# Summing the first norm's input on TensorE: x from its rounded halves times an identity, in place of a second load of x

## The chip, the cores and the metric

The kernel runs on the 8 cores of one Trainium2 chip. A core has TensorE (PE, matmuls), VectorE (DVE), ScalarE (ACT), GpSimd (POOL), a queue for transfers (SP, SyncE) and 16 DMA engines. On-chip data lie in SBUF (128 partitions); matmuls write to PSUM, which has 8 banks of 128 x 512 float32. The metric is the time on the device in microseconds, that of the slowest core.

## The reference

One decoder layer for 512 tokens of width 1024. Only its first third matters here:

```python
D_MODEL, SEQ, D_FF = 1024, 512, 2816
DEEPNORM_ALPHA = 2.0 ** 0.25          # DEPTH is 1

def layer_norm(x, g, b):
    mu = mean(x); var = mean((x - mu) ** 2)
    return (x - mu) * rsqrt(var + LN_EPS) * g + b

def swiglu_ffn(x, w_in, w_down):
    a, b = split(x @ w_in, 2)
    return (silu(a) * b) @ w_down

x = layer_norm(ALPHA * x + 0.5 * swiglu_ffn(x, ffn1_w_in, ffn1_w_down), ln1_g, ln1_b)   # the change is here
mix = hybrid_mixer(x, mem, ...)       # three attention branches with gates
x = layer_norm(ALPHA * x + mix, ln2_g, ln2_b)
x = layer_norm(ALPHA * x + 0.5 * swiglu_ffn(x, ffn2_w_in, ffn2_w_down), ln3_g, ln3_b)
```

## The kernel before

Every core computes the first feed-forward and its norm for all 512 tokens (rotated so that its own 64 come first), since keys and values need all of them; from the queries on it works on its own 64 tokens. The order of all work is written out by hand for each engine, with semaphores between them.

**The split products.** Up to the keys and values a float32 product is made of three matmuls on rounded halves: ScalarE rounds a block to the format fp32r (`hi`, line 651 or 667), VectorE or GpSimd subtracts to get the rest (`lo`, lines 930, 940 and 606), and PE adds hi x hi, hi x lo and lo x hi. The halves of x with features on partitions are `xhi` and `xlo` (8 chunks of 128 features by 512 tokens each); they are made at the start and are read by the up projection. Later products, on the core's own tokens, are plain float32.

**The first feed-forward.** The up projection (L1384) takes 22 steps of 128 hidden features; all but the first three are products of 128 x 256 whose results VectorE and ScalarE join. `hidden(f)` (L1029 on) multiplies silu(a) with b and with 0.5 into `h`. In the last step the third and fourth product of feature 21 are held back.

**The down projection** (`token_block`, L1436). For each of 22 blocks of weights, and for 4 tiles t of 128 tokens, six matmuls of 128 x 512 add to banks 2t and 2t+1; after it the eight banks hold 0.5 times the feed-forward in token order. It starts with blocks 0 and 1 for tiles 2 and 3, with the held products between them; then come tiles 0 and 1 of these blocks; from block 2 all tiles; the last four blocks go tile by tile, so that tile 0 is done first. GpSimd makes the low halves of its blocks but the first, which VectorE makes (`low(USED["dn1"])`), just before it joins the held products (`join_22`, L1022).

**The norm** (`norm(t)`, L1096 on). VectorE waits for the tile's banks and for `X[:, t]`, which SP loaded from x in token order (L592, 4 x 512 KB, among the loads of the down projection's weights), and computes r = ALPHA * X + bank (L1105), statistics of r in two halves (L1107, L1108), their merging (L1110), and after ScalarE's square root of var + LN_EPS (L770) the reciprocal (L1112) and two passes that subtract, multiply and add (L1113, L1115) into X. Its order is norm 0, norm 1, the low halves of tiles 0 and 1, norm 2, norm 3, the low halves of 2 and 3. PE turns the normed tile with eight 128 x 128 transposes (`turn_tile`, L1447): tiles 0 and 1 within the last down blocks, tile 2 after the projections `cq` and `mq` of the own tokens, tile 3 after the first gate block and the folds of q (L1495). ScalarE and VectorE split the turned tile into `x1hi` and `x1lo`.

**Loads.** SP issues all weight blocks in the order of use, each as soon as the block that held its place has been used (`w_used`, L564) or a stage has ended (L545: the whole down projection; L547: all tiles turned). X lies where `xhi` was.

The second feed-forward adds its input on PE in a similar way: the halves of ALPHA times x2, streamed 512 columns wide through `ident_r` (L1713; `ident_r` is cast at L1282).

Of the kernel before, what the change touches and what calls it, by code (L numbers as in the profile page):

```python
# [21 lines left out]
ALU = mybir.AluOpType  # L22
# [4 lines left out]
P = 128  # L27
# [168 lines left out]
def shape_constants():  # L196


    c = np.zeros((P, CONSTS), np.float32)
    c[:, 0:P] = np.eye(P)  # L200
    c[:, P:P + OWN] = np.concatenate([np.eye(OWN)] * (P // OWN))
    c[:, P + OWN:2 * P + OWN] = 1.0
    c[:, 2 * P + OWN:3 * P + OWN] = 0.5 * np.tile(np.eye(OWN), (2, 2))
    s = c[:, 3 * P + OWN:]
    half = ROPE // 2
    inv = (10000.0 ** (-np.arange(half, dtype=np.float64) / half)).astype(np.float32)
    s[NOPE:NOPE + half, 0] = inv
    s[NOPE + half:NOPE + ROPE, 0] = inv
    s[NOPE:NOPE + half, 1] = -1.0
    s[NOPE + half:NOPE + ROPE, 1] = 1.0  # L210
    s[:, 2] = LN_EPS
    s[:, 3] = RMS_EPS
    s[:, 4] = np.pi / 2
    return c


# [10 lines left out]
def layer_program(nc, xT, x, memT, positions, weights, consts, mask_in, seen_in, ones_in, gate_bias, q_norm, kv_norm,  # L227
                  forget_bias, ln1_g, ln1_b, ln2_g, ln2_b, ln3_g, ln3_b, out):
    with ExitStack() as ctx:
# [208 lines left out]
        p1_done, p3_done, p6_done, c11, c12, c22 = sem("p1_done"), sem("p3_done"), sem("p6_done"), sem("c11"), sem("c12"), sem("c22")  # L438
        w_hi, w_lo_pool, w_lo_vec, w_used = sem("w_hi"), sem("w_lo_pool"), sem("w_lo_vec"), sem("w_used")
        x_in = [sem(f"x_in{i}") for i in range(len(CHUNKS))]  # L440
        xt_in = [sem(f"xt_in{t}") for t in range(NT)]
        c_in, k_in, mem_in = sem("c_in"), sem("k_in"), sem("mem_in")
        ln1_in, ln2_in, ln3_in = sem("ln1_in"), sem("ln2_in"), sem("ln3_in")
        tab_in, f_rows, y_out = sem("tab_in"), sem("f_rows"), sem("y_out")
# [91 lines left out]
        def _(sp):  # L536
# [51 lines left out]
                    sp.wait_ge(w_used, FIRST)  # L588
                    sp.dma_start(pos[NOPE:QK_MLA, :], positions.partition_broadcast(ROPE)).then_inc(tab_in, 16)

            for t in range(NT):
                sp.dma_start(X[:, t, :], x[t * P:(t + 1) * P, :]).then_inc(xt_in[t], 16)  # L592
            for n in LOADS[late:]:
                load(n)
            sp.wait_ge(n3_v, 8)
# [4 lines left out]
        @blk.gpsimd  # L600
        def _(pool):
            nc.gpsimd.memset(zeros[:], 0.0).then_inc(zeroed, 1)
            for n in SPLIT[FIRST:]:
                if low_by_pool[n]:
                    pool.wait_ge(w_hi, highs[n])
                    nc.gpsimd.tensor_tensor(parts_of(n)[1][:], RAW[raw_place[n]][:], parts_of(n)[0][:].bitcast(F32),  # L606
                                            ALU.subtract).then_inc(w_lo_pool, 1)

            def by_halves(dst, src, s):

                for half, rows in enumerate((LOW, HIGH)):
                    pool.dma_start(dst[rows, :], src[half * NB:(half + 1) * NB].partition_broadcast(OWN)).then_inc(s, 16)

            pool.wait_ge(w_used, USED["dn1"])
            for i, br in enumerate(GATE_ORDER):
                if i == 2:
                    pool.wait_ge(w_used, last_of("dn1") + 1)
                by_halves(gates[:, i, :], gate_bias[br * D:(br + 1) * D], gb_in[i])

            pool.wait_ge(w_used, K_LAST)  # L620
            pool.dma_start(Kfox[NOPE + 1:NOPE + 2, :, :], ones_in[None]).then_inc(f_rows, 16)
            pool.dma_start(Qfox[NOPE:NOPE + 1, :, :], ones_in[None, :, 0:OWN]).then_inc(f_rows, 16)
            pool.wait_ge(rot, 4)
            pool.wait_ge(w_used, USED["uK0"])
            pool.dma_start(Kmla[NOPE:QK_MLA, :, :],
                           kf[NOPE:QK_MLA, :].unsqueeze(1).broadcast_to([ROPE, HEADS, S])).then_inc(k_rope, 16)
            pool.wait_ge(fg_v, 4)
            pool.dma_start(Kfox[NOPE:NOPE + 1, :, :], fneg[0:HEADS, :]).then_inc(f_rows, 16)
            pool.dma_start(Qfox[NOPE + 1:NOPE + 2, :, :], fsum[0:HEADS, 0:OWN]).then_inc(f_rows, 16)
            pool.wait_ge(rot, 8)  # L630
            by_halves(ln2[0], ln2_g, ln2_in)
            by_halves(ln2[1], ln2_b, ln2_in)
            pool.wait_ge(w_used, USED["a0"])
            by_halves(ln3[0], ln3_g, ln3_in)
            by_halves(ln3[1], ln3_b, ln3_in)
# [3 lines left out]
        def _(act):  # L639
# [127 lines left out]

            def deviation(q, src_sem, count, done):
                act.wait_ge(src_sem, count)
                nc.scalar.activation(rstd[0:q, 0:1], mvar[0:q, 1:2], ACT.Sqrt, bias=small[0:q, 2:3]).then_inc(done, 1)  # L770

            def turn_high(t):
                act.wait_ge(t_done, t + 1)
# [147 lines left out]
        def _(dve):  # L921
# [107 lines left out]
            def hidden(f):  # L1029
                dve.wait_ge(silu_done, f + 1)  # L1030
                if f < PLAIN:
                    dve.wait_ge(w_used, USED[f"up{f}"] + 2)
                    nc.vector.scalar_tensor_tensor(h[:, f, :], silu[:, f % 2, :], 0.5, ps[:, 2 * (f % 2) + 1, :],
                                                   ALU.mult, ALU.mult).then_inc(h_done, 1)
                else:
                    dve.wait_ge(w_used, USED[f"pb{f}"] + 1)
                    nc.vector.scalar_tensor_tensor(h[:, f, HALF[0]], silu[:, f % 2, HALF[0]], 0.5, zone(Z_AB[f % 2]),
                                                   ALU.mult, ALU.mult)
                    nc.vector.scalar_tensor_tensor(h[:, f, HALF[1]], silu[:, f % 2, HALF[1]], 0.5, h[:, f, HALF[1]],
                                                   ALU.mult, ALU.mult).then_inc(h_done, 1)  # L1040

            for i, (k, k_end) in enumerate(CHUNKS):
# [13 lines left out]
            for f in range(PLAIN, NF):  # L1056
# [27 lines left out]
                elif f > MEM_AFTER + 8 and f - MEM_AFTER - 9 < RING:  # L1084
                    hidden_rest(f - MEM_AFTER - 9)
            low(USED["dn1"])
            join_22(NF - 1)
            join_12(NF - 1)
            hidden(NF - 1)
# [4 lines left out]
            def norm(t):  # L1094
# [3 lines left out]
                    dve.wait_ge(y_done, t + 1)  # L1098
                else:
                    dve.wait_ge(w_used, last_of("dn1") + 1)  # L1100
                dve.wait_ge(xt_in[t], 16)
                dve.wait_ge(ln1_in, 32)
                if t:
                    dve.wait_ge(ln_v, 6 * t)
                nc.vector.scalar_tensor_tensor(r, X[:, t, :], ALPHA, y, ALU.mult, ALU.add).then_inc(ln_v, 1)  # L1105
                dve.wait_ge(ln_v, 6 * t + 1)
                nc.vector.bn_stats(stats[:, 0, :], r[:, 0:NB])  # L1107
                nc.vector.bn_stats(stats[:, 1, :], r[:, NB:D]).then_inc(ln_v, 1)  # L1108
                dve.wait_ge(ln_v, 6 * t + 2)
                nc.vector.bn_aggr(mvar, moments[:, 0:12]).then_inc(ln_v, 1)  # L1110
                dve.wait_ge(ln_sd, t + 1)
                nc.vector.reciprocal(rstd[:, 0:1], rstd[:, 0:1]).then_inc(ln_v, 1)  # L1112
                nc.vector.scalar_tensor_tensor(r, r, mvar[:, 0:1], lng[:], ALU.subtract, ALU.mult).then_inc(ln_v, 1)  # L1113
                dve.wait_ge(ln_v, 6 * t + 5)
                nc.vector.scalar_tensor_tensor(X[:, t, :], r, rstd[:, 0:1], lnb[:], ALU.mult, ALU.add).then_inc(ln_v, 1)  # L1115

# [183 lines left out]
        def _(pe):  # L1300
# [136 lines left out]
            def token_block(n, f, t, start, stop):  # L1437
                for i, (hp, w) in enumerate(passes((hhi, hlo), parts_of(n))):
                    for half in range(2):
                        ins = mm(ps[:, 2 * t + half, :], hp[:, f % RING, t * P:(t + 1) * P],  # L1440
                                 w[:, half * NB:(half + 1) * NB], start=start and i == 0, stop=stop and i == 2)
                return ins

            def turn_tile(t):
# [3 lines left out]
                                              X[:, t, k * P:(k + 1) * P], ident)  # L1448
                ins.then_inc(t_done, 1)

            pe.wait_ge(mem_ev, 6)
            for f in range(2):
                pe.wait_ge(hs_lo, f + 1)
                wait_low(pe, USED["dn1"] + f)
                for t in (2, 3):
                    token_block(USED["dn1"] + f, f, t, f == 0, False)
                if f == 0:
                    third_product(NF - 1)
                    fourth_product(NF - 1)
            pe.wait_ge(h_done, NF)  # L1460
            for f in range(NF - RING):
                n = USED["dn1"] + f
                if f >= 2:
                    pe.wait_ge(hs_lo, f + 1)
                    wait_low(pe, n)
                for t in (0, 1) if f < 2 else range(NT):
                    ins = token_block(n, f, t, f == 0, False)
                ins.then_inc(w_used, 1)
            pe.wait_ge(c_in, 16)
            for t in range(NT):  # L1470
# [355 lines left out]
```

## Time and profile before

| | |
|---|---|
| two timed runs | 618.90 and 632.12 us, median 625.51 |
| profiled execution | 617.88 us |
| its span on the eight cores | 610.9 to 616.3 us |
| core shown | core 1, 616.3 us |
| mean granted PE clock of the cores | 0.986 to 0.994 |
| read from HBM | 118.96 MB |

The page describes one profiled execution on the slowest core. From its chain that ended last:

```profile
PE 90%; DMA 4%; DVE 2%; issue 2%; ACT 1%; POOL 0%; DVEq 0%; ACTq 0%; POOLq 0%
PE ps L1384 31%; PE ps L1440 19%; PE ps L1313 14%; PE ps L1331 13%; PE ps L1580 4%; DMA raw_p<-weights 3%; PE ps L1370 2%; PE ps L1341 2%; PE ps L1608 1%; PE ps L1557 1%; PE ps L1565 1%; DMA raw_first<-weights 1%; PE ps L1618 1%; PE ps L1649 1%; PE ps L1447 1%
```

How to read it: the first line says that 90% of the chain of work that leads to the end is PE's, the second splits it by line of the kernel: 31% is the up projection (L1384), 19% the down projection (L1440). "out<-in" names the tiles an instruction writes and reads, `ps` is PSUM. In all rows times are microseconds from the span's start unless marked ns; PEld is PE's load of the stationary operand, written as an engine of its own. A plain float32 matmul is recorded as two (or an even number of) matmuls, one of fp32r as one.

### The profile page before, as it was taken

Reading aid. Unit: us, or ns where it says so; the run is one execution under the profiler, and the core shown is the slowest. Engines: PE = TensorE matmul, PEld = TensorE weight load, DVE = VectorE, ACT = ScalarE, POOL = GpSimd, SP = SyncE. Lnnn points to the kernel's source line nnn. Section 1 sums busy time; section 2 is a strip of 40 time slices with the busy share of each in tenths; the row PEclk is TensorE's granted clock in tenths of the full one; section 3 lists DMA queues with packets and bytes.
Section 4 is the critical chain, followed back from the end, with each engine's and each line's share of the span. In section 5 each row is a group of like instructions: output and inputs, shape, how many; then the busy total and the mean of one; then the engine's idle time right before and its main releaser. Section 6 shows DMA issues by size and latency. Waiting matters only on the chain.

```text
span 616.3 us, 10331 instructions; the slowest of 8 cores (610.9 to 616.3 us)
## 1 busy us (share of the span) xinstructions
PE 595.6 (97%) x3619; PEld 461.9 (75%) x3619; DVE 311.6 (51%) x459; ACT 238.0 (39%) x357; POOL 61.4 (10%) x45
## 2 busy tenths in 40 slices
PE   7999999999999999999999999998999999979994
PEld 5889999999999999988888876484655775423431
DVE  3888977788789887411111148635644244020001
ACT  4546455545465645453222312316336322111010
POOL 0000000000000000354444430000010000010000
PEclk8999999999999999999999999999899999989998
DMA  8782243434233324299931323998688996999994
GB/s 216 253 280 75 71 137 104 137 104 137 70 109 98 122 86 138 69 285 341 314 117 35 102 69 102 298 334 284 171 240 250 331 339 235 306 313 329 340 311 165
DMA packets 38369, 120.43 MB, mean 195 GB/s; under 512 B 4784, under 2 KB 8512, under 8 KB 38320
## 3 DMA queue, kind: packets, MB, share of 16 engines
q1 hardware_dynamic: 36240, 116.72, 59.9%
q0 software_dynamic: 944, 2.40, 1.8%
q10 hardware_dynamic: 1136, 0.66, 0.4%
q8 instruction: 30, 0.49, 0.3%
q14 instruction: 19, 0.16, 0.1%
HBM read 118.96 MB, written 0.26 MB: 193 GB/s over the span
## 4 chain that ended last, share of the span: by engine, by line
PE 90%; DMA 4%; DVE 2%; issue 2%; ACT 1%; POOL 0%; DVEq 0%; ACTq 0%; POOLq 0%
PE ps L1384 31%; PE ps L1440 19%; PE ps L1313 14%; PE ps L1331 13%; PE ps L1580 4%; DMA raw_p<-weights 3%; PE ps L1370 2%; PE ps L1341 2%; PE ps L1608 1%; PE ps L1557 1%; PE ps L1565 1%; DMA raw_first<-weights 1%; PE ps L1618 1%; PE ps L1649 1%; PE ps L1447 1%
## 5 line engine op out<-in xcount | busy, mean ns | idle before, releaser
L1384 PE MATMUL ps<-T_hi,whi 128*128 128x256 f32 x304 | 86.0, 283 | 0.0
L1384 PE MATMUL ps<-T_lo,whi 128*128 128x256 f32 x304 | 86.0, 283 | 0.0
L651 ACT ACTIVATE whi<-raw_s 128x1024 fp32r<-128x1024 f32 x57 | 60.1, 1058 | 33.9 <-PE ps L1384 23.0
L1384 PE MATMUL ps<-xhi,whi 128*128 128x256 f32 x228 | 64.6, 283 | 0.2 <-DVE h L1022 0.2
L1384 PE MATMUL ps<-xlo,whi 128*128 128x256 f32 x228 | 64.5, 283 | 0.0
L1384 PE MATMUL ps<-xhi,wlo_s 128*128 128x256 f32 x216 | 61.1, 283 | 0.0
L930 DVE TENSOR_TENSOR wlo_s<-raw_s,whi 128x1024 fp32r<-128x1024 f32 x46 | 56.1, 1223 | 9.8 <-ACT whi L651 8.2
L1384 PEld LDWEIGHTS ps<-T_hi,whi 128*128 128x128 f32 x304 | 58.4, 192 | 0.0
L1384 PEld LDWEIGHTS ps<-T_lo,whi 128*128 128x128 f32 x304 | 58.4, 192 | 0.0
L940 DVE TENSOR_TENSOR hlo<-h,hhi 128x512 fp32r<-128x512 f32 x22 | 16.0, 728 | 82.6 <-ACT hhi L667 82.6
L1440 PE MATMUL ps<-whi,hhi 128*128 128x512 f32 x176 | 54.6, 391 | 0.7 <-DVE wlo_s L930 0.4
L606 POOL TENSOR_TENSOR wlo_s<-raw_s,whi 128x1024 fp32r<-128x1024 f32 x11 | 26.9, 2460 | 279.8 <-ACT whi L651 279.8
L1440 PE MATMUL ps<-whi,hlo 128*128 128x512 f32 x176 | 54.2, 389 | 0.0
L1384 PEld LDWEIGHTS ps<-xhi,whi 128*128 128x128 f32 x228 | 43.7, 192 | 0.7 <-issue 0.4
L1384 PEld LDWEIGHTS ps<-xlo,whi 128*128 128x128 f32 x228 | 43.7, 192 | 0.2
L1384 PE MATMUL ps<-T_hi,wlo_r 128*128 128x256 f32 x152 | 43.0, 283 | 0.0
L1384 PEld LDWEIGHTS ps<-xhi,wlo_s 128*128 128x128 f32 x216 | 41.4, 192 | 0.0
L667 ACT ACTIVATE hhi<-h 128x512 fp32r<-128x512 f32 x22 | 13.9, 631 | 64.0 <-PE ps L1440 64.0
L1440 PEld LDWEIGHTS ps<-whi,hhi 128*128 128x128 f32 x176 | 32.7, 188 | 7.7 <-issue 1.2
L1440 PEld LDWEIGHTS ps<-whi,hlo 128*128 128x128 f32 x176 | 33.0, 188 | 6.9
L1440 PE MATMUL ps<-wlo_s,hhi 128*128 128x512 f32 x96 | 29.6, 390 | 0.0
L1384 PEld LDWEIGHTS ps<-T_hi,wlo_r 128*128 128x128 f32 x152 | 29.2, 192 | 0.0
(365 smaller groups left out, 1177.5 us busy)
## 6 DMA issues: line engine op xcount, KB each, us to landing
raw_s<-weights SPq DMA_DIRECT2D x77, 512.0 KB, 5.7
raw_e<-weights SPq DMA_DIRECT2D x28, 512.0 KB, 13.3
raw_r<-weights SPq DMA_DIRECT2D x26, 512.0 KB, 13.9
raw_a<-weights SPq DMA_DIRECT2D x14, 512.0 KB, 14.6
raw_x<-weights SPq DMA_DIRECT2D x13, 512.0 KB, 12.3
raw_q<-weights SPq DMA_DIRECT2D x13, 512.0 KB, 10.4
raw_h<-weights SPq DMA_DIRECT2D x8, 512.0 KB, 4.8
raw_a<-weights SPq DMA_DIRECT2D x7, 384.0 KB, 14.6
```

The lines of the kernel that those rows point to most:

```text
L606: nc.gpsimd.tensor_tensor(parts_of(n)[1][:], RAW[raw_place[n]][:], parts_of(n)[0][:].bitcast(F32), ALU.subtract).then_inc(w_lo_pool, 1)
L651: nc.scalar.activation(parts_of(n)[0][:], RAW[raw_place[n]][:], ACT.Copy).then_inc(w_hi, 1)
L667: return nc.scalar.activation(dst, src, ACT.Copy)
L930: nc.vector.tensor_tensor(parts_of(n)[1][:], RAW[raw_place[n]][:], parts_of(n)[0][:].bitcast(F32), ALU.subtract).then_inc(w_lo_vec, 1)
L940: return nc.vector.tensor_tensor(dst, src, hi.bitcast(F32), ALU.subtract)
L1313: ins = mm(ps[:, bank, 0:width], weights_of(w, P)[:, k, :], xp[:, k, :], start=k == 0 and i == 0, stop=k == KD - 1 and i == 2)
L1331: ins = mm(ps[rows, bank, 0:width], lhs[:, k, :], raw_of(n)[:, half * width:(half + 1) * width], start=fresh and k == 0, stop=k == (chunks ...
L1341: ins = mm(ps[rows, bank, 0:width], lhs[:, 2 * i + half, :], raw_of(n)[:, half * width:(half + 1) * width], start=i == 0, stop=i == len(ns ...
L1370: ins = mm(ps[:, 6 + kb, :], mp[:, 2 * j + k, kb * P:(kb + 1) * P], weights_of(w, NB)[:, k, :], start=j == 0 and k == 0 and i == 0, stop=j ...
L1384: ins = mm(zone(bank), w_k, xp[:, k, :], start=fresh and k == 0 and i == 0, stop=k == KD // 2 - 1 and i == 2, skip_group_check=not fresh)
L1440: ins = mm(ps[:, 2 * t + half, :], hp[:, f % RING, t * P:(t + 1) * P], w[:, half * NB:(half + 1) * NB], start=start and i == 0, stop=stop ...
L1580: ins = mm(ps[:, BANK[f"fv{t}"], :], xp[:, 2 * j + kk, t * P:(t + 1) * P], weights_of(w, NB)[:, kk, :], start=j == 0 and kk == 0 and i == ...
```

## The change

The input of the first norm is summed in PSUM. Before the down projection of tiles 2 and 3, and again before that of tiles 0 and 1, PE multiplies the chunks of `xhi` and `xlo` (stationary, 128 features x 128 tokens) with a 128 x 128 identity in fp32r (streamed), which turns them into token order and adds the halves: per tile 8 chunks x 2 halves, 64 matmuls of 128 columns in all. The down blocks add to these banks and no longer start them. To make the sum x + (0.5 / ALPHA) * ffn, `hidden` scales with 0.5 / ALPHA; the norm is the same if LN_EPS becomes LN_EPS / ALPHA^2, which is a new constant. VectorE casts the identity between the low half of the first down block and the join. The norm loses its first operation and reads the bank; SP no longer loads X. GpSimd's loads of the gate bias, which lie over `xlo`, wait for the end of the additions.

```diff
             for t in range(NT):
-                sp.dma_start(X[:, t, :], x[t * P:(t + 1) * P, :]).then_inc(xt_in[t], 16)
...
-            pool.wait_ge(w_used, USED["dn1"])
+            pool.wait_ge(x_added, 1)
...
-                nc.scalar.activation(rstd[0:q, 0:1], mvar[0:q, 1:2], ACT.Sqrt, bias=small[0:q, 2:3]).then_inc(done, 1)
+                nc.scalar.activation(rstd[0:q, 0:1], mvar[0:q, 1:2], ACT.Sqrt, bias=small[0:q, 5:6]).then_inc(done, 1)
...
-                    nc.vector.scalar_tensor_tensor(h[:, f, :], silu[:, f % 2, :], 0.5, ps[:, 2 * (f % 2) + 1, :],
+                    nc.vector.scalar_tensor_tensor(h[:, f, :], silu[:, f % 2, :], 0.5 / ALPHA, ps[:, 2 * (f % 2) + 1, :],
...
             low(USED["dn1"])
+            dve.wait_ge(c_in, 16)
+            nc.vector.tensor_copy(ident_r[:], ident).then_inc(ident_done, 1)
             join_22(NF - 1)
...
-                dve.wait_ge(xt_in[t], 16)
...
-                nc.vector.scalar_tensor_tensor(r, X[:, t, :], ALPHA, y, ALU.mult, ALU.add).then_inc(ln_v, 1)
-                dve.wait_ge(ln_v, 6 * t + 1)
-                nc.vector.bn_stats(stats[:, 0, :], r[:, 0:NB])
-                nc.vector.bn_stats(stats[:, 1, :], r[:, NB:D]).then_inc(ln_v, 1)
+                nc.vector.bn_stats(stats[:, 0, :], y[:, 0:NB])
+                nc.vector.bn_stats(stats[:, 1, :], y[:, NB:D]).then_inc(ln_v, 2)
...
-                nc.vector.scalar_tensor_tensor(r, r, mvar[:, 0:1], lng[:], ALU.subtract, ALU.mult).then_inc(ln_v, 1)
+                nc.vector.scalar_tensor_tensor(r, y, mvar[:, 0:1], lng[:], ALU.subtract, ALU.mult).then_inc(ln_v, 1)
...
+            def add_x(t):
+
+                for half in range(2):
+                    for k in range(4):
+                        for i, part in enumerate((xhi, xlo)):
+                            ins = mm(ps[:, 2 * t + half, k * P:(k + 1) * P], part[:, 4 * half + k, t * P:(t + 1) * P],
+                                     ident_r[:], start=k == 0 and i == 0, stop=False, skip_group_check=True)
+                return ins
+
             pe.wait_ge(mem_ev, 6)
+            pe.wait_ge(ident_done, 1)
+            for t in (2, 3):
+                add_x(t)
             for f in range(2):
                 pe.wait_ge(hs_lo, f + 1)
                 wait_low(pe, USED["dn1"] + f)
                 for t in (2, 3):
-                    token_block(USED["dn1"] + f, f, t, f == 0, False)
+                    token_block(USED["dn1"] + f, f, t, False, False)
...
             pe.wait_ge(h_done, NF)
+            add_x(0)
+            add_x(1).then_inc(x_added, 1)
```

The order on PE where the down projection begins, before. `T_hi`, `T_lo` and `wlo_d` belong to the last up product, L1440 is the down projection with `hhi` and `hlo` stationary, and the L1384 rows at the end are the held product:

```order
L1384 MATMUL ps<-T_hi,whi_232 128x256
L1384 MATMUL ps<-T_lo,whi_232 128x256
L1384 MATMUL ps<-T_hi,wlo_d_230 128x256
L1440 MATMUL ps<-whi_234,hhi 128x512 x2
L1440 MATMUL ps<-wlo_s_184,hhi 128x512 x2
L1440 MATMUL ps<-whi_234,hlo 128x512 x2
```

The same place on PE of the changed kernel, where line 1455 is the addition of x (32 rows that alternate between the halves; two ends are shown) and L1438 the down projection:

```order
L1382 MATMUL ps<-T_hi,wlo_d_230 128x256
L1455 MATMUL ps<-ident_r,xhi 128x128
L1455 MATMUL ps<-ident_r,xlo 128x128
...
L1438 MATMUL ps<-whi_234,hhi 128x512 x2
L1438 MATMUL ps<-wlo_s_184,hhi 128x512 x2
L1438 MATMUL ps<-whi_234,hlo 128x512 x2
```

The 32 additions stand between the last up product and the first down block; 32 more stand in the same way between the part of block 1 for tiles 2 and 3 and the part of block 0 for tiles 0 and 1.

The order on VectorE at the same place and then at the first norm, before:

```order
L930 TENSOR_TENSOR wlo_s_184<-raw_s_140,whi_234 128x1024
L1022 TENSOR_TENSOR h<-U_out,ps 128x256
...
L940 TENSOR_TENSOR hlo<-h,hhi 128x512 x18
L1105 SCALAR_TENSOR_TENSOR res<-X,ps 128x1024
L1107 BN_STATS moments<-res 128x6
L1108 BN_STATS moments<-res 128x6
```

And of the changed kernel:

```order
L929 TENSOR_TENSOR wlo_s_184<-raw_s_140,whi_234 128x1024
L1087 CAST ident_r<-cst 128x128
L1021 TENSOR_TENSOR h<-U_out,ps 128x256
...
L939 TENSOR_TENSOR hlo<-h,hhi 128x512 x18
L1105 BN_STATS moments<-ps 128x6
L1106 BN_STATS moments<-ps 128x6
```

The cast stands between the low half of the first down block and the join, and the sum with X is gone from the head of each norm.

## Rows read from the trace of the kernel before

**Rows 1.** The page's first part: busy us, share of the span, instructions.

```profile
PE 595.6 (97%) x3619; PEld 461.9 (75%) x3619; DVE 311.6 (51%) x459; ACT 238.0 (39%) x357; POOL 61.4 (10%) x45
```

**Rows 2.** The chain of waits in order of time: start, us, what.

```profile
163.62 87.85 PE ps L1384 x732
...
260.61 95.24 PE ps L1440 x420
...
370.00 0.88 PE ps L1447 x8
...
589.22 18.64 DMA raw_p<-weights
```

**Rows 3.** Busy us by stage, then granted clock, DMA share, GB/s.

```profile
262.00:290.00 28.00, 28.00 (x125) 23.18 (x125) 4.27 (x5) 10.92 (x14) 14.77 (x6) 1.00 0.99 309
356.00:380.00 24.00, 23.72 (x114) 19.26 (x114) 15.35 (x19) 4.54 (x7) 4.53 (x5) 1.00 0.25 66
380.00:400.00 20.00, 20.00 (x116) 8.42 (x117) 13.89 (x18) 6.60 (x10) 1.03 (x2) 1.00 0.91 275
590.00:616.30 26.30, 18.23 (x81) 5.47 (x79) 2.87 (x8) 2.27 (x4) 0.00 (x0) 0.93 0.67 224
```

**Rows 4.** What PE waited for, 250 to 400 us: total, times, longest.

```profile
PE ps L1440 <- DVE wlo_s L930: 0.4, 1, 0.4
PE ps L1440 <- POOL wlo_s L606: 0.3, 1, 0.3
```

**Rows 5.** Timeline of norms (VectorE) and turns (PE): start, us, engine, line.

```profile
362.06 1.22 DVE L1105 SCALAR_TENSOR_TENSOR res<-X,ps 128x1024 f32<-128x1024 f32 x1 [4.70 <-PE ps L1440]
363.38 0.69 DVE L1107 BATCH_NORM_STATS2 moments<-res 128x6 f32<-128x512 f32 x1
...
366.94 1.28 DVE L1115 SCALAR_TENSOR_TENSOR X<-res,moments,lnb 128x1024 f32<-128x1024 f32 x1
...
369.84 1.03 PE L1447 MATMUL ps<-cst,X 128*128 128x128 f32 x8
...
370.63 0.71 PE L1440 MATMUL ps<-whi,hhi 128*128 128x512 f32 x2
...
373.20 1.28 DVE L1115 SCALAR_TENSOR_TENSOR X<-res,moments,lnb 128x1024 f32<-128x1024 f32 x1
...
374.36 0.62 PE L1440 MATMUL ps<-whi,hlo 128*128 128x512 f32 x2
...
374.81 1.03 PE L1447 MATMUL ps<-cst,X 128*128 128x128 f32 x8
...
389.68 1.28 DVE L1115 SCALAR_TENSOR_TENSOR X<-res,moments,lnb 128x1024 f32<-128x1024 f32 x1 [0.46 <-DVE res L1113]
...
391.12 1.09 PE L1447 MATMUL ps<-cst,X 128*128 128x128 f32 x8
```

**Rows 6.** DMA issues (KB, us to landing), and waits of the SP queue.

```profile
X<-x SPq DMA_DIRECT2D x4, 512.0 KB, 15.7
...
SPq L564 <- PE ps L1440: 18.7, 1, 18.7
...
SPq L545 <- PE ps L1440: 4.6, 1, 4.6
```

**Rows 7.** VectorE's cast of the identity, and its timeline at the first down block.

```profile
L1282 DVE CAST ident_r<-cst x1: 217/217/217, 544.9 to 544.9; 128x128 fp32r<-128x128 f32 x1
...
253.37 1.22 DVE L930 TENSOR_TENSOR wlo_s<-raw_s,whi 128x1024 fp32r<-128x1024 f32 x1
...
254.97 0.42 DVE L1022 TENSOR_TENSOR h<-U_out,ps 128x256 f32<-128x256 f32 x1 [0.38 <-ACT U_out L667]
```

**Rows 8.** Timeline of plain float32 matmuls of 128 by 128 by 128.

```profile
531.02 0.39 PE L1671 MATMUL ps<-cst,branch 128*128 128x128 f32 x2
...
531.91 0.39 PE L1671 MATMUL ps<-cst,branch 128*128 128x128 f32 x2
```

More of the change, by code:

```diff
@@ L213, in shape_constants @@
     s[:, 4] = np.pi / 2
+    s[:, 5] = LN_EPS / ALPHA ** 2
     return c
@@ L440, in layer_program @@
         x_in = [sem(f"x_in{i}") for i in range(len(CHUNKS))]
-        xt_in = [sem(f"xt_in{t}") for t in range(NT)]
+        x_added, ident_done = sem("x_added"), sem("ident_done")
         c_in, k_in, mem_in = sem("c_in"), sem("k_in"), sem("mem_in")
@@ L589, in _ @@
                     sp.dma_start(pos[NOPE:QK_MLA, :], positions.partition_broadcast(ROPE)).then_inc(tab_in, 16)
-            for t in range(NT):
-                sp.dma_start(X[:, t, :], x[t * P:(t + 1) * P, :]).then_inc(xt_in[t], 16)
             for n in LOADS[late:]:
@@ L1036, in hidden @@
                     dve.wait_ge(w_used, USED[f"pb{f}"] + 1)
-                    nc.vector.scalar_tensor_tensor(h[:, f, HALF[0]], silu[:, f % 2, HALF[0]], 0.5, zone(Z_AB[f % 2]),
+                    nc.vector.scalar_tensor_tensor(h[:, f, HALF[0]], silu[:, f % 2, HALF[0]], 0.5 / ALPHA, zone(Z_AB[f % 2]),
                                                    ALU.mult, ALU.mult)
-                    nc.vector.scalar_tensor_tensor(h[:, f, HALF[1]], silu[:, f % 2, HALF[1]], 0.5, h[:, f, HALF[1]],
+                    nc.vector.scalar_tensor_tensor(h[:, f, HALF[1]], silu[:, f % 2, HALF[1]], 0.5 / ALPHA, h[:, f, HALF[1]],
                                                    ALU.mult, ALU.mult).then_inc(h_done, 1)
@@ L1440, in token_block @@
                         ins = mm(ps[:, 2 * t + half, :], hp[:, f % RING, t * P:(t + 1) * P],
-                                 w[:, half * NB:(half + 1) * NB], start=start and i == 0, stop=stop and i == 2)
+                                 w[:, half * NB:(half + 1) * NB], start=start and i == 0, stop=stop and i == 2,
+                                 skip_group_check=True)
                 return ins
@@ L1466, in _ @@
                 for t in (0, 1) if f < 2 else range(NT):
-                    ins = token_block(n, f, t, f == 0, False)
+                    ins = token_block(n, f, t, False, False)
                 ins.then_inc(w_used, 1)
```

## Prediction

> **What bounds the kernel now.** I read four views in this order. First the page's busy times [rows 1]: TensorE (PE) is busy 97% of the span, VectorE 51%, so an edit that gives work to PE and takes it from VectorE moves work towards the fuller engine. Second the chain of waits over the stretch of the change [rows 2]: from 260.61 us on it is one piece of 420 down-projection matmuls, and the turn of x at 370.00 stands in it as PE work too. Third the table by stage [rows 3]: between 262 and 290 us PE shows no idle time (28.00 of 28.00), between 356 and 380 it lacks 0.28, between 380 and 400 nothing; its clock is granted in full (1.00, which is 2.4 GHz). Busy time flatters PE, since pipelined matmuls overlap, so the spacing in the chain is the measure below. Fourth what PE waits for between 250 and 400 us [rows 4]: 0.4 us for the low half of the first down block, by VectorE, and 0.3 us for one by GpSimd. It waits for no norm and for no transfer there. So in this stretch time is the number of matmuls times their spacing.
>
> **What the change removes.** (a) On VectorE, per tile of 128 tokens, the sum of X and the bank. It starts at 362.06 and the statistics start at 363.38 [rows 5], so the chain of one norm shortens by 1.32 us, that of four by 5.3. The other operations keep their sizes; statistics and the next pass now read the bank. What is that worth to PE? The first norm writes X until 366.94 + 1.28 = 368.22, PE turns it at 369.84: 1.6 us early already. The second ends at 373.20 + 1.28 = 374.48 and its turn begins at 374.81. The matmul pair before began at 374.36, and two at 0.227 each end their turn at 374.81, so PE comes no later than without the norm. The third stands further ahead of its turn, since the query projection of this core lies between. The fourth ends at 389.68 + 1.28 = 390.96, and its turn starts at 391.12; that is tight, but PE's waits [rows 4] name no norm. A norm that is 1.3 to 2.6 us earlier therefore meets a PE that isn't there yet. I take a gain of 0, at most 0.2.
>
> (b) The four loads of X, 512 KB each [rows 6]. They are issued while the DMA engines are 0.99 busy (262 to 290 us [rows 3]), so the weights behind them land earlier. But PE waited for none of these weights, and by 356 to 380 the share has fallen to 0.25: the queue waits for blocks to be used (18.7 us at one wait for a down-projection matmul [rows 6]). Worth 0. Were weights ever late there, up to 2.1 MB at 309 GB/s, 6.8 us, could come back; rows 4 exclude it.
>
> **What it adds.** (c) On VectorE one cast of the identity ahead of the join. The same cast takes 217 ns at the second feed-forward [rows 7]. It sits behind the low half [rows 7] for which PE already waits, so it lengthens the 0.4 us wait by about 0.2. Behind it in VectorE's queue stands the join of the last up product, which started at 254.97 after ScalarE; the low half ended at 253.37 + 1.22 = 254.59, so the cast fits into that idle 0.38 and nobody is late for it.
>
> (d) On PE 64 matmuls: 4 tiles, 8 chunks of features, 2 halves. Each loads 128 columns of x and streams 128 columns of identity, in the single-pass format of the other split products. The first 32 stand ahead of the first down block, the other 32 between the parts of blocks 0 and 1. No engine is short of work for them and PE has no idle time to hide them, so all count. The price is the question, as no matmul of this format in the kernel streams under 256 columns. Bounds from the nearest rows:
> - Below: 732 with 256 columns take 87.85 us, 120 ns each; 420 with 512 take 95.24, 227 each [rows 2]. That is 107 ns for 256 columns and a fixed 13; continued to 128 columns it gives 67 ns, if nothing but the stream counts.
> - Near: a turn of x is the same shape, 128 stationary columns, 128 streamed, one record each. PE goes from the first turn matmul at 369.84 to the next down matmul at 370.63 [rows 5]: 8 in 0.79 us, 99 ns each. In the chain the group costs 0.88 [rows 2], so some 0.09 for the change of kind.
> - Above: ordinary float32, also 128 by 128 by 128, comes as two records and starts one every 0.2225 us (from 531.02 to 531.91 in four steps [rows 8]).
>
> I take the turn's 99 ns, the only row with one record and this shape. 67 would be reached only if a load of 128 columns fits under 53 ns of streaming, and the turns speak against that. Sum: 64 x 0.099 = 6.3, two groups at 0.09 = 0.2, cast 0.2, norms 0: **+6.7 us**.
>
> The Trainium skill bears on the price ("TensorE: Matmul & The Clock Gate"). Its section "Back-to-back issue gap" has a stream of weight loads and matmuls at about 81 ns each for 128 columns; an estimate by that is 64 x 81 ns = 5.2 us. Its section "LDWEIGHTS (loading the stationary operand)" makes a load take columns divided by 1.2 GHz, 107 ns here; if loads set the pace the estimate is 6.8 us. Both speak against the change in the same way: cutting the stream to 128 columns doesn't cut the cost in proportion. No row of before has this shape in this format.
>
> **Does the delay reach the end?** The last stretch is paced by transfers: the chain ends in 18.64 us of a weight block [rows 2], so a late PE could be absorbed there. But these transfers are themselves held by used blocks. At the end of the down projection the DMA share is 0.25, and the queue waits 4.6 us for its last matmul [rows 6] before the next burst (0.91 from 380 us). The delay lies ahead of that point, so bursts and PE shift together. I pass on all of it.
>
> The sum is made against the profiled execution, 617.88 us with a span of 616.3. That lies just under the lower of the two runs shown (618.9) and 1.2% under their median, 625.51, which the other (632.12) pulls up. 617.88 + 6.7 = 624.6.
>
> **The rivals.**
> 1. A streamed identity of 128 columns is charged like ordinary float32. For it: the same shape there costs 222 ns, and no row shows the single-pass format below 256 columns. Against: that price belongs to two records with two slow passes, and the added ones are one record. Time: 64 x 0.2225 = 14.2, and 0.4, so 632.5, slower by 2.4%. It decides from (12.4 - 0.4) / 64 = 188 ns upwards. Chance 0.15.
> 2. Loads hide under the stream and the price is 67 ns: 4.3 + 0.4, so 622.6. Against: the turns. Chance 0.15.
> 3. The change doesn't lengthen the kernel, because the transfer-paced tail absorbs the delay: 618 to 619. For it: the 18.64 us of DMA in the chain and PE busy only 18.23 of the last 26.3 us [rows 3]. Against: the low DMA share before 380. Chance 0.08.
> 4. PE does wait behind the norms in a way that the records hide, and the shorter norm pays back: each of four turns at most 1.32, so 5.3; 619.3 at best. Faster by over 2% isn't reachable by it. Chance 0.04.
> The forecast itself (95 to 115 ns, all passed on; 624.3 to 625.6): 0.58.
>
> **How the numbers follow.** About 2% is what a measurement of this kernel can tell from no change, 12.4 us here. Slower by more is rival 1, 0.15. Faster by more would need 12 us out of a stretch where PE waits 0.7 us: 0.01. The rest, 0.84, is within. The range goes from rival 3 (619) to rival 1 with half a microsecond of spread (633).
>
> **What the profile after would show.** Right: 32 matmuls of line 1455 at once and 32 more some 10 us later, starting one every 0.1 us; the norm's first operation is the statistics on the bank; turns preceded by norms that ended over 1 us earlier; every event after 380 us later by 6 to 7 us; the DMA bursts too. The price is wrong if the spacing of those 64 is under 0.08 or over 0.12. The pass-on is wrong if the down projection ends 6 to 7 us later and the span does not. The zero for the norms is wrong if a piece of chain between 360 and 400 us is shorter by more than 0.3 us. The zero for the loads is wrong if PE's small wait for GpSimd's low half moves.

## The result: slower by 2.0%, and the profile after

| | before | after |
|---|---|---|
| median of all timed runs | 625.81 us | 632.59 us |
| ratio | 1 | 1.0204, interval 1.0186 to 1.0223 |
| profiled execution | 617.88 us | 631.02 us |
| its slowest core (core 1 in both) | 616.3 us | 629.5 us |

The medians are over all runs, also those in which the cores of a die had a lower granted clock than the others; the ratio and the single times given with the experiments leave these out, but the ratios of experiments 1 to 3 compare runs in which both kernels had cores at 0.96 to 0.97. The interval lies above 1 as a whole, so the change is a loss; it reaches to both sides of 2%, so whether the loss is over 2% stays open. The forecast was +6.7 us in the profiled execution; +13.1 came. The page's first part, as [rows 1]:

```profile
PE 605.4 (96%) x3683; PEld 472.7 (75%) x3683; DVE 309.2 (49%) x456; ACT 238.2 (38%) x357; POOL 61.3 (10%) x45
```

PE has the 64 matmuls more that the change adds (3683 - 3619) and 9.8 us more of busy time; 3.4 us of the span's +13.2 are then no work of PE. The chain of waits of the same core tells where it is, in order of time (start, us, what); it answers to [rows 2]:

```profile
164.65 87.85 PE ps L1382 x732
...
255.62 2.30 DVE ident_r L1087
...
258.05 7.06 PE ps L1455 x32
265.11 4.17 PE ps L1438 x12
...
272.15 2.75 PE ps L1438 x12
274.90 3.52 PE ps L1455 x32
...
385.18 0.87 PE ps L1446 x8
```

Three things differ from what was foreseen. A cast of the identity stands in the chain for 2.30 us, though [rows 7] has it at 217 ns. The first 32 additions take 7.06 us (221 ns each) on this core, the second 32 take 3.52 (110 ns each). And the 12 matmuls of the first down block take 4.17 us, where the next 12 take 2.75. The rows of the two casts (ns, least, median, most, then when):

```profile
L1087 DVE CAST ident_r<-cst x1: 2373/2373/2373, 255.5 to 255.5; 128x128 fp32r<-128x128 f32 x1
L1280 DVE CAST ident_r<-cst x1: 216/216/216, 557.3 to 557.3; 128x128 fp32r<-128x128 f32 x1
```

And what PE waited for, where [rows 4] had VectorE's low half (total, times, longest):

```profile
PE ps L1455 <- DVE ident_r L1087: 2.7, 1, 2.7
PE ps L1438 <- POOL wlo_s L605: 0.3, 1, 0.3
```

The same cast of the same data takes eleven times as long at its new place; on the eight cores it took 2366 to 2377 ns. The timeline shows its neighbours, VectorE's and GpSimd's (start, us, engine, line, operation):

```profile
255.53 2.37 DVE L1087 CAST ident_r<-cst 128x128 fp32r<-128x128 f32 x1
...
255.24 4.90 POOL L605 TENSOR_TENSOR wlo_s<-raw_s,whi 128x1024 fp32r<-128x1024 f32 x2 [253.86 <-ACT whi L650]
```

GpSimd starts the first of two subtractions at 255.24, 0.29 us ahead of the cast. Two take 4.90, one 2.45, so the first ends near 257.69; the cast ends at 257.90, which is that plus the 0.22 us that it takes alone. The cast looks as if it waits for the end of GpSimd's instruction. And the table by stretch (PE, PEld, DVE, ACT, POOL busy, then granted clock, DMA share, GB/s):

```profile
253.00:255.00 2.00, 2.00 (x19) 2.00 (x18) 2.00 (x4) 1.62 (x2) 0.00 (x0) 1.00 0.62 209
255.00:258.00 3.00, 0.36 (x4) 0.15 (x2) 3.00 (x3) 1.41 (x3) 2.76 (x2) 0.95 0.09 36
258.00:261.00 3.00, 2.95 (x14) 2.98 (x15) 0.23 (x1) 0.00 (x0) 2.14 (x1) 0.50 0.02 5
261.00:265.00 4.00, 4.00 (x21) 4.00 (x20) 0.00 (x0) 0.00 (x0) 0.00 (x0) 0.50 0.00 0
265.00:269.30 4.30, 4.30 (x15) 3.44 (x15) 0.00 (x0) 0.00 (x0) 0.00 (x0) 0.66 0.00 0
```

PE works without a gap to 255, is busy 0.36 of the next 3 us, and then has a granted clock of 0.50 (1.2 GHz) up to 265 and for part of the 4.3 us after that. On all eight cores PE waits 2.7 us for the cast and its clock falls, but not at the same moment: the first 32 additions take 5.45 to 7.06 us and the first down block behind them 3.94 to 5.18, together 9.76 to 11.41. On core 2, the one with 5.45, PE starts the additions at 256.45 and is at the full clock up to 258. In the kernel before, the clock stood at 1.00 here, as [rows 3] have it from 262 us on and this row of its core 7 for the 12 us ahead of that:

```profile
250.00:262.00 12.00, 11.60 (x77) 10.53 (x76) 4.63 (x8) 6.27 (x9) 5.00 (x2) 1.00 0.23 73
```

The norms did what was said: VectorE's rows of the first norm, and PE's of its turn, against [rows 5]:

```profile
377.17 0.70 DVE L1105 BATCH_NORM_STATS2 moments<-ps 128x6 f32<-128x512 f32 x1 [4.63 <-PE ps L1438]
...
380.73 1.28 DVE L1113 SCALAR_TENSOR_TENSOR X<-res,moments,lnb 128x1024 f32<-128x1024 f32 x1
...
385.02 1.03 PE L1446 MATMUL ps<-cst,X 128*128 128x128 f32 x8
```

X is complete at 380.73 + 1.28 = 382.01, 3.0 us ahead of its turn, where it was 1.6 us ahead before. PE's turn piece is 0.87 us, where it was 0.88.

### The profile page after: what moved, and what is told of

Read it like the earlier page. It is cut to its first block, busy times and chain, and to the rows that moved or that the text cites. A ratio compares the mean times of both kernels' runs of the same rounds, so it can differ in the third digit from the quotient of the medians.

```text
span 629.5 us, 10446 instructions; the slowest of 8 cores (624.2 to 629.5 us)
## 1 busy us (share of the span) xinstructions
PE 605.4 (96%) x3683; PEld 472.7 (75%) x3683; DVE 309.2 (49%) x456; ACT 238.2 (38%) x357; POOL 61.3 (10%) x45
## 4 chain that ended last, share of the span: by engine, by line
PE 83%; SPq 5%; DMA 4%; DVE 3%; issue 2%; ACT 1%; POOL 0%; DVEq 0%; ACTq 0%; POOLq 0%
PE ps L1382 30%; PE ps L1438 19%; PE ps L1311 13%; PE ps L1329 7%; SPq L566 5%; PE ps L1593 4%; DMA raw_p<-weights 3%; PE ps L1368 2%; PE ps L1455 2%; DMA raw_first<-weights 2%; PE ps L1339 2%; PE ps L1621 1%; PE ps L1570 1%; PE ps L1578 1%; PE ps L1631 1%
## 5 line engine op out<-in xcount | busy, mean ns | idle before, releaser
L1438 PE MATMUL ps<-whi,hhi 128*128 128x512 f32 x176 | 55.3, 395 | 0.3 <-POOL wlo_s L605 0.3
L1438 PE MATMUL ps<-whi,hlo 128*128 128x512 f32 x176 | 54.7, 392 | 0.0
L666 ACT ACTIVATE hhi<-h 128x512 fp32r<-128x512 f32 x22 | 13.9, 630 | 67.6 <-PE ps L1438 67.6
L1438 PEld LDWEIGHTS ps<-whi,hlo 128*128 128x128 f32 x176 | 33.3, 189 | 7.1
L1438 PEld LDWEIGHTS ps<-whi,hhi 128*128 128x128 f32 x176 | 33.1, 191 | 7.2 <-issue 0.7
L1438 PE MATMUL ps<-wlo_s,hhi 128*128 128x512 f32 x96 | 30.1, 395 | 0.0
```

The lines of the kernel that those rows point to most:

```text
L666: return nc.scalar.activation(dst, src, ACT.Copy)
```

## Experiments

**How they are compared.** Each takes one core of a profiled execution, of those with a mean granted clock of 0.98 or more. Its chain gives the time from the start of the 732 up-projection matmuls (in some chains they stand with the next 24, as 756) to the first piece of 24 matmuls of the keys (L1313 before, L1311 after). Everything that the change touches on PE lies between. The rows for core 7 of the kernel before, with the first down block between them:

```profile
162.85 87.85 PE ps L1384 x732
...
253.97 2.97 PE ps L1440 x12
...
398.43 5.66 PE ps L1313 x24
```

and for core 7 of the changed kernel, with what lies at the change:

```profile
163.06 87.85 PE ps L1382 x732
...
254.03 2.30 DVE ident_r L1087
...
256.46 7.06 PE ps L1455 x32
263.52 3.94 PE ps L1438 x12
...
412.62 5.66 PE ps L1311 x24
```

| kernel | start, key block | path us | against before |
|---|---|---|---|
| before | 162.85, 398.43 | 235.58 | 0 |
| after | 163.06, 412.62 | 249.56 | +13.98 |
| cast early | 163.17, 405.37 | 242.20 | +6.62 |
| GpSimd after the cast | 163.11, 406.10 | 242.99 | +7.41 |
| cast on ScalarE | 163.04, 406.12 | 243.08 | +7.50 |
| wait kept warm | 162.82, 407.94 | 245.12 | +9.54 |
| block first | 163.19, 406.05 | 242.86 | +7.28 |
| no additions | 163.14, 398.74 | 235.60 | +0.02 |
| high halves only | 163.35, 401.98 | 238.63 | +3.05 |
| before, with the cast | 163.26, 398.88 | 235.62 | +0.04 |

The path hardly depends on the core: on all eight it is 235.56 to 235.60 us in the kernel before, and within 0.06 us of the row above in the other kernels but two. The changed kernel has 248.31 (core 2) to 249.97, as its clock falls earlier or later, so +13.98 is core 7's and +12.7 to +14.4 that of the eight. The cast on ScalarE has one core that stands out (see there).

The theory after the first look (A): the cast is slow because GpSimd's instruction runs beside it; PE's wait for it is long enough for the clock to fall to its lower level, and the additions and the block behind them then run at that clock. Rivals: B, the cast is slow for a reason of its own at that place (its first use, its input); C, the first group of additions is slow by itself, whatever PE did before.

**1. The cast early,** in the up projection's step 9, far from any work of GpSimd.

```diff
                 elif 9 <= f < 12:
+                    if f == 9:
+                        dve.wait_ge(c_in, 16)
+                        nc.vector.tensor_copy(ident_r[:], ident).then_inc(ident_done, 1)
                     rotary_angles(f - 9)
...
             low(USED["dn1"])
-            dve.wait_ge(c_in, 16)
-            nc.vector.tensor_copy(ident_r[:], ident).then_inc(ident_done, 1)
```

> The changed kernel with one edit: VectorE casts the identity at up step 9, some 150 us before it is needed. Theory A (the cast took 2.37 us since GpSimd's first low half was running on the SBUF path the two engines share; PE stood idle over 3 us for it, and its clock fell to half): here GpSimd is idle when the cast runs, so it takes 0.22 us; PE starts the additions within 0.5 us of the last up product at a granted clock of 1.00; both groups of 32 take 3.5 us (110 ns each, as the second group did); the time is 7 to 8 us under the changed kernel and 6.5 to 7.5 us over the one before: ratio to before 1.010 to 1.012. Theory B (the first cast of its kind is slow wherever it stands, by code or constants that have to come): the cast takes 2.3 us here too, though hidden. Theory C (the first group is slow of itself, 220 ns a matmul, and the clock is no cause): the first group still takes 7 us and the time falls by 3 us only, ratio 1.015.

Measured: ratio to the kernel before 1.0120 (1.0096 to 1.0144), and on the path +6.62. The cast's row, core 7:

```profile
L1084 DVE CAST ident_r<-cst x1: 220/220/220, 121.6 to 121.6; 128x128 fp32r<-128x128 f32 x1
```

And the chain there:

```profile
253.88 3.52 PE ps L1456 x32
257.41 2.81 PE ps L1439 x12
...
265.84 3.52 PE ps L1456 x32
```

First use or not, the cast takes 220 ns here, and both groups take 3.52. C falls: the first group is as fast as the second when PE comes to it from work. What is left is the price of the additions, 7.04, less the 0.4 us wait for the low half [rows 4], which they now fill: 6.64, and 6.62 is on the path. (PE starts them 90.71 us into the path, 253.88 - 163.17, where it started the first down block at 91.12 before, 253.97 - 162.85.)

**2. The cast where it was, GpSimd later.** GpSimd's next low half waits for the cast.

```diff
             for n in SPLIT[FIRST:]:
                 if low_by_pool[n]:
+                    if n == USED["dn1"] + 1:
+                        pool.wait_ge(ident_done, 1)
                     pool.wait_ge(w_hi, highs[n])
```

> The changed kernel with one edit: the cast stays where it is, and GpSimd's first low half (block 1 of the down projection) waits for the cast to be done. Theory A: the cast takes 0.22 us, the additions start about 0.3 us after the low half of block 0, the clock stays at 1.00, the first group takes 3.5 us; GpSimd's two low halves come about 0.6 us later, which nobody waits for. Ratio to before 1.011 to 1.013. Theory B: the cast keeps its 2.37 us, now GpSimd starts 2.9 us later, and the ratio stays at 1.020.

Measured: ratio 1.0124 (1.0104 to 1.0144), path +7.41. The cast and GpSimd in the timeline of core 6:

```profile
254.00 0.22 DVE L1089 CAST ident_r<-cst 128x128 fp32r<-128x128 f32 x1
...
254.44 4.72 POOL L607 TENSOR_TENSOR wlo_s<-raw_s,whi 128x1024 fp32r<-128x1024 f32 x2 [253.06 <-DVE ident_r L1089]
```

The chain there:

```profile
254.36 3.76 PE ps L1457 x32
258.13 2.82 PE ps L1440 x12
```

The same instruction, with the same input, behind the same instruction on its own engine: 0.22 us. Only GpSimd's start was moved. That leaves nothing of B. This kernel does what the prediction had reckoned with: a short cast behind the low half, and PE on the additions 91.25 us into the path (254.36 - 163.11), 0.5 us later than with the cast early. The first group takes 3.76 here, 0.24 more than with no wait in front of it. The +7.41 is what stands against the forecast of +6.7.

The Trainium skill has the rule for it ("SBUF — State Buffer", section "Who interferes with whom"): VectorE and GpSimd share a pair of SBUF ports, a copy or a cast on VectorE can take it, and whoever issues first keeps it for its whole instruction while "the other **fully blocks** (not throttle)". These runs agree, with 2373 ns against 216 to 221. The same section says that a VectorE instruction with two inputs in SBUF meets GpSimd's reads as well. The kernel before had rows that show it, and the prediction didn't read them (VectorE, then GpSimd, core 1):

```profile
266.91 0.69 DVE L940 TENSOR_TENSOR hlo<-h,hhi 128x512 fp32r<-128x512 f32 x1 [5.43 <-ACT hhi L667]
269.63 1.23 DVE L940 TENSOR_TENSOR hlo<-h,hhi 128x512 fp32r<-128x512 f32 x1 [2.03 <-ACT hhi L667]
275.07 0.96 DVE L940 TENSOR_TENSOR hlo<-h,hhi 128x512 fp32r<-128x512 f32 x1 [4.21 <-ACT hhi L667]
...
267.90 7.58 POOL L606 TENSOR_TENSOR wlo_s<-raw_s,whi 128x1024 fp32r<-128x1024 f32 x3 [8.70 <-ACT whi L651]
```

One operation took 0.69 us alone and 1.23 and 0.96 while GpSimd's three ran, from 267.90 to 275.48.

**3. The cast on ScalarE,** ahead of its copy of the third product, with VectorE's taken out.

```diff
+                if f == NF - 1:
+                    act.wait_ge(c_in, 16)
+                    copy(ident_r[:], ident).then_inc(ident_done, 1)
                 copy(U3s[:], zone(Z_AB[f % 2])).then_inc(u3_out, 1)
```

> The changed kernel with one edit: ScalarE casts the identity, ahead of its copy of the last third product, while GpSimd's low half runs. Theory A (only VectorE shares the path with GpSimd): the cast takes under 0.35 us beside the running GpSimd operation; PE starts within 1 us of the last up product; clock 1.00; ratio to before 1.011 to 1.013. If what held the cast were SBUF as a whole at that moment, ScalarE's would take 2 us as well and the ratio stay at 1.020.

Measured: ratio 1.0258, but with an interval from 1.0143 to 1.0374, too wide for a verdict on the time. Core 6, first the cast:

```profile
L666 ACT ACTIVATE ident_r<-cst x1: 309/309/309, 254.0 to 254.0; 128x128 fp32r<-128x128 f32 x1
```

GpSimd at that time, in the timeline:

```profile
253.63 4.94 POOL L605 TENSOR_TENSOR wlo_s<-raw_s,whi 128x1024 fp32r<-128x1024 f32 x2 [252.26 <-ACT whi L650]
```

Beside GpSimd's work, ScalarE's cast takes 309 ns (309 to 311 on the eight cores), so a block of 2 us doesn't reach ScalarE, and this path (+7.50) is that of the second experiment. Seven cores agree on it (+7.49 to +7.52). On core 2, whose mean granted clock was 0.963, the first group took 4.67 us and the block 5.08 behind the same short wait, and the path was +10.69; what took its clock there isn't known.

**4. The slow cast, with PE kept at work.** PE runs 24 matmuls for nothing, into a bank that the additions then open anew, before it waits.

```diff
             pe.wait_ge(mem_ev, 6)
+            for _ in range(24):
+                mm(ps[:, 4, 0:P], xhi[:, 0, 0:P], xlo[:, 0, 0:P], start=True, stop=True)
             pe.wait_ge(ident_done, 1)
```

> The changed kernel with one addition: before PE waits for the cast it runs 24 matmuls of 128 columns on xhi and xlo whose result is cleared by the additions (work that the kernel doesn't need). The cast still takes 2.37 us and the additions still start some 3.6 us after the last up product. If the half clock comes from PE's idle time (theory A), the clock stays at 1.00, the first group takes 3.5 us instead of 7.06 and the twelve down matmuls behind it 2.8 instead of 4.2: 4.5 to 5 us under the changed kernel, ratio to before 1.012 to 1.014. If the first group is slow by itself (theory C), nothing changes: 1.020.

Measured: one time, 625.68, with none of the kernel before to hold it against. The path, core 2: +9.54. The cast:

```profile
L1087 DVE CAST ident_r<-cst x1: 2399/2399/2399, 253.7 to 253.7; 128x128 fp32r<-128x128 f32 x1
```

The chain:

```profile
253.53 2.63 PE ps L1461 x24
256.25 3.76 PE ps L1455 x32
260.01 2.80 PE ps L1438 x12
```

PE starts the additions 93.43 us after the start of the path, as in the changed kernel (256.46 - 163.06 = 93.40), so it comes as late. But it comes from work, and the group takes 3.76 instead of 7.06 and the block 2.80 instead of 3.94. These 3.30 + 1.14 = 4.44 us are the whole difference of the two paths (13.98 - 9.54). On the eight cores the path is 245.11 to 245.16 here and 248.31 to 249.97 in the changed kernel, so the clock is worth 3.2 to 4.8 us. It splits the loss in two: the wait, and the clock that the wait takes away.

**5. No additions.** x is left out of the norm; the cast is early. The rest of the change stays: no load of X, the short norm.

```diff
-            for t in (2, 3):
-                add_x(t)
...
-            add_x(0)
-            add_x(1).then_inc(x_added, 1)
```

> The run with the early cast, without the 64 matmuls that add x (so the norm is that of the feed-forward alone, the output leaves x out): shorter norms, no loads of X, the identity cast early. It measures what the change gives back. Theory A (nothing: PE waits for no norm and for none of the weights behind X): PE's path from the last up product to the first key block as before within 0.2 us, the time as before within 0.3%. Rival (the shorter norm or the 2.1 MB less pay): up to 5 us, 0.8%, faster than before.

Measured: +0.02 on the path; one time, 618.86, beside 618.84 and 619.93 of the kernel before (one run against two, so no interval). The path is as long as before to 0.02 us: what the change removes is worth nothing there.

**6. High halves only.** 32 additions instead of 64, the low half of x left out of the norm; the cast is early.

```diff
-                        for i, part in enumerate((xhi, xlo)):
+                        for i, part in enumerate((xhi,)):
```

> The run with the early cast, with only the high half of x added: 32 matmuls in place of 64 (x enters the norm rounded). If each costs its spacing in the trace, 110 ns: 3.5 us under the run with the early cast, 3.1 us (0.5%) over the one before. If part of the cost is fixed per group, or hidden, less than 3.5 us comes back.

Measured: two groups of 16 at 1.74 us, 109 ns each, and +3.05 on the path; one time, 623.05. That is 2 x 1.74 - 0.4 = 3.08. With experiments 5 and 1, the path is 0, 32 and 64 additions long by +0.02, +3.05 and +6.62: from 32 on the price is the count times 110 ns, less 0.4.

**7. The block first.** The first down block opens the banks, and the additions of tiles 2 and 3 follow it. The cast stays slow.

```diff
                 for t in (2, 3):
-                    token_block(USED["dn1"] + f, f, t, False, False)
+                    token_block(USED["dn1"] + f, f, t, f == 0, False)
                 if f == 0:
+                    pe.wait_ge(ident_done, 1)
+                    for t in (2, 3):
+                        add_x(t, False)
```

> The changed kernel with the cast where it is, beside GpSimd's low half, but for tiles 2 and 3 the twelve down matmuls of block 0 come first on PE and start the banks; the 32 additions follow, then the held product. The cast still takes 2.3 to 2.4 us; it ends some 3.3 us after PE's last up product, while PE has 0.4 us of waiting and 2.8 us of matmuls, so at most 0.3 us of idle time are left and the clock stays at 1.00. Theory A: as the early cast, 6.5 to 7.3 us over before (1.010 to 1.012).

Measured: path +7.28; one time, 628.53, set by a core that has lost 2.3 us more in the stage behind (see "Passing on" below). The cast in the timeline of core 4:

```profile
254.07 2.43 DVE L1087 CAST ident_r<-cst 128x128 fp32r<-128x128 f32 x1
```

The chain there:

```profile
254.30 2.99 PE ps L1438 x12
257.29 3.52 PE ps L1455 x32
```

The cast takes 2.43 us, and PE has 2.99 us of work in the meantime and waits only its old 0.4. The additions cost 7.04 and the path no more than that and the 0.24 us that are spread over several pieces. So the slow cast alone costs next to nothing; its place in front of an idle PE does.

**8. The kernel before, with the cast alone** where the change put it, read by nobody for now.

```diff
             low(USED["dn1"])
+            dve.wait_ge(c_in, 16)
+            nc.vector.tensor_copy(ident_r[:], ident)
```

> The kernel before with the cast added at the changed kernel's place, its result unused there and waited for by nobody. Theory A: the cast takes 2.3 to 2.4 us again and holds the join of the last up product behind it on VectorE by about 2 us; PE reaches the held third product 3.0 us after its first down matmul and may wait up to 0.5 us there; its clock stays at 1.00. The time is that of before within 0.6 us. If a held VectorE instruction by itself costs PE its clock, 4 us or more are lost.

Measured: 619.45 and 619.48, beside 618.84 and 619.93; path +0.04. The timeline of core 4, VectorE and GpSimd:

```profile
254.15 2.43 DVE L1088 CAST ident_r<-cst 128x128 fp32r<-128x128 f32 x1
256.50 0.41 DVE L1022 TENSOR_TENSOR h<-U_out,ps 128x256 f32<-128x256 f32 x1
...
253.85 5.00 POOL L606 TENSOR_TENSOR wlo_s<-raw_s,whi 128x1024 fp32r<-128x1024 f32 x2 [252.48 <-ACT whi L651]
```

The cast is slow in the old kernel too. Behind it the join starts 93.24 us into the path (256.50 - 163.26) instead of 91.35 ([rows 7] less [rows 2], 254.97 - 163.62). The prediction had the join not delayed; it is delayed by 1.9 us, and nobody is late for it.

No kernel tried beats the one before. Experiment 5 says why none of this form can: nothing comes in to pay for the 64 matmuls.

## Why the prediction was wrong

The sum was +6.7 us; on the path there are +13.98, of which the profiled span shows 13.2.

**The cast (c): the step that failed.** It was "a 0.2 us longer wait", from a duration measured where GpSimd does nothing at all. At the new place it was 2.37 us. It cost 7.4 us (13.98 - 6.62), in three parts, each the difference of two rows that stand above: PE starts the additions 93.40 us into the path instead of 90.71 (253.88 - 163.17), 2.7 us; the first group took 7.06 at the lower clock instead of 3.52, 3.5 us; the block behind it 3.94 instead of 2.81, 1.1 us. Of the last two, 4.4 us are the clock (experiment 4) and 0.24 come with any wait ahead of the group (experiments 2 and 4). The view that would have told was at hand. The prediction looked at VectorE's queue around the place, and not at what GpSimd did at that moment; in the kernel before, on core 1, it had begun 0.38 us before the low half was done at 254.59:

```profile
254.21 4.99 POOL L606 TENSOR_TENSOR wlo_s<-raw_s,whi 128x1024 fp32r<-128x1024 f32 x2 [252.85 <-ACT whi L651]
```

And the prediction had no rival in which PE's longer wait costs clock.

**The price of an addition (d): right mechanism, a size too low.** 99 ns were taken from the turns, 110 were measured, in two groups of 3.52; 7.0 us instead of 6.5 with the changes of kind, and 7.3 (3.76 + 3.52) behind a short wait. It lies in the band of 80 to 120 ns that the prediction gave for a right price; the first group's 221 ns lies outside it, for the clock. The estimates from the Trainium skill's "TensorE: Matmul & The Clock Gate" were 5.2 us (81 ns, "Back-to-back issue gap") and 6.8 us (107 ns, "LDWEIGHTS (loading the stationary operand)"): the second, where the weight load sets the pace, is the near one. These 128 columns cost 110 ns where 256 cost 120 [rows 2].

**The wait for the low half: right.** In the changed kernel the additions stand behind the cast and the cast behind the low half, so they can't fill the 0.4 us, and the prediction didn't count on it. With a short cast there (experiment 2) PE starts 0.13 us later than before (91.25 against 91.12), where the forecast had 0.2. The path is then +7.41 against a forecast of +6.7, and the 0.7 between them are the price of the additions. That 6.7 is near the +6.62 of experiment 1 is luck: there the additions do fill the 0.4 us and no cast is in the way, and this makes up for additions that were priced too low.

**The norms (a) and the loads (b): right.** With both kept and the additions gone, the path is the old one to 0.02 us. X is done 3.0 us ahead of its turn instead of 1.6, and PE's wait for GpSimd's low half is 0.3 us in both kernels.

**Passing on: right, nearly.** Core 1 of the changed kernel starts the 732 matmuls 1.0 us later than before, is 15.2 us late at its first key block (414.43, against 399.22) and 13.2 us at its end. Most of what came back lies in one piece of 16 matmuls of the stage behind. The chain of the kernel before:

```profile
430.57 5.91 PE ps L1331 x16
```

The chain of the changed kernel:

```profile
445.09 3.58 PE ps L1329 x16
```

This is 2.3 us less. In the window from 420 to 440 us the kernel before had a granted clock of 0.83 on this core, the changed one in the same stage, from 435 to 455, 1.00. This differs from core to core: in the same execution of the kernel before this piece took 4.56 on core 6 and 3.58 on the other six, though cores 0, 1, 6 and 7 had waited alike just before it (1.7 to 1.8 us at one wait for VectorE, 0.6 for ScalarE). The changed kernel has 3.58 on all eight, and every other kernel here has cores of both kinds (with the block first, 5.90 and 5.92 on its two slowest cores). So core 1 of the kernel before was slowed here and that of the changed kernel was not, and the span's +13.2 is that much short. The medians of the eight spans, 613.4 and 627.3 us, differ by 13.9, as the path does. Whether the change makes the slow piece rarer can't be told from one execution. The tail, which rival 3 had absorb the delay, is again 18.63 us of a weight block, and 13.2 us late (602.37 against 589.22).

**The rivals.** The profiled 631.02 us lie inside the range that was given, near its upper end, which is rival 1's. Rival 1, "charged like ordinary float32", gave 632.5 for this execution, 1.5 too much (the median of 632.59 is that of all runs and not of this execution), and its mechanism isn't what happened. It had every addition at 222 ns; the first 32 were at 221 (on three cores, at less on the others) because the clock was halved, the other 32 at 110. The total comes near because a long wait and a slow block make up for the rest. Rival 2 (67 ns) fell, as did rivals 3 and 4.

## What to carry to other kernels

The duration of an operation of VectorE is that of its neighbourhood: before one is moved or added, look up what GpSimd does in those microseconds, and price a cast at up to one whole instruction of GpSimd more (here 217 ns became 2.37 us); an operation with two inputs in SBUF gets longer beside GpSimd too (0.69 us became 0.96 and 1.23). A wait for TensorE has two prices, its length and the clock that may fall in it; here 2.7 us of waiting brought 4.4 us more behind it (3.2 to 4.8 over the eight cores). So prepare a constant long before its first reader, or put work that doesn't need it in front of the wait; and when work goes to a busy engine, first ask with an experiment that leaves it out what the removed part is worth.

## What the hardware showed

- VectorE's cast of 128 x 128 took 215 to 221 ns where GpSimd did nothing and 2366 to 2433 ns where a GpSimd subtraction had begun just before, on every core. ScalarE's took 309 to 311 ns in the same company.
- A stretch of 3 us in which PE was busy 0.36 was followed by a granted clock of 0.50 up to 265 us, although PE had work again from 258.05 on (core 1 of the changed kernel). The same happened on the other seven cores, on core 2 only after PE had been at work again for over 1.5 us. Waits of 0.5 to 0.7 us in the same place left it at the full clock, but for one core of 16.
- 128 x 128 x 128 matmuls on rounded halves, each with its own weight load, take 110 ns in a row at the full clock and 221 ns at half. With half of the columns of the up projection's matmuls they save 8% of their time (110 against 120).
